# Packed copies of every fourth column of u for four projection chunks, and a later gather of cached keys

## What was changed

ACT makes two new tiles, `lane_hi` and `lane_lo` (each 128 partitions x 8 x 128), right after `h_tok`: copies of every fourth column of `u_hi` and `u_lo`, packed. `ka1`, `ka2`, `va1` and `va2` load their stationary operand from these. The two tiles lie where `key_b` lies later (in the memory of the dead `h`), so the gather of `key_b` moves: POOL now issues it after the five `lo_half` of `va1`, `va2`, `qa0`, `qa1`, `qa2`, and after a wait for the result of `va2`, the last reader of the copies.

```diff
     after = Placed(nc, h_at)
+    lane_hi = after("lane_hi", [P, KD, P], F32R)
+    lane_lo = after("lane_lo", [P, KD, P], F32R)
+    after = Placed(nc, h_at)
     key_b = after("key_b", [P, 2 * SMP, 512])
...
+            for c in ("va1", "va2", "qa0", "qa1", "qa2"):
+                lo_half(c)
             pool.wait_ge(idx_made, 1)
+
+            wait_full(pool, "va2")
             for x in range(2 * SMP):
                 gather(key_b, kb_pool, x, key_b_in)
-            for c in ("va1", "va2", "qa0", "qa1", "qa2"):
-                lo_half(c)
 
             wait_full(pool, "bo3")
...
+            act.wait_ge(u_made, 3 * KD)
+            act.activation(lane_hi[:], u_hi[:, :, LANE_COLS].bitcast(F32), ACT.Copy).then_inc(lane_made, 1)
+            act.activation(lane_lo[:], u_lo[:, :, LANE_COLS].bitcast(F32), ACT.Copy).then_inc(lane_made, 1)
             sigmoid(0)
...
+            def lane_values(chunk):
+
+                pe.wait_ge(lane_made, 2)
+                wait_split(chunk)
+                top, low = parts(chunk, KD)
+                out = begin(chunk)
+                for k in range(KD):
+                    mm = product(out[:, 0:CW], lane_hi[:, k, :], lane_lo[:, k, :], top[:, k, :], low[:, k, :],
+                                 k == 0, k == KD - 1)
+                end(mm, chunk)
...
             for g in range(2):
-                values(f"ka{g + 1}", f"ka{g + 1}", (LANE_COLS,))
+                lane_values(f"ka{g + 1}")
...
-            values("va1", "va1", (LANE_COLS,))
+            lane_values("va1")
...
-            values("va2", "va2", (LANE_COLS,))
+            lane_values("va2")
```

More of the change, by code:

```diff
@@ L343, in step_program @@
         ux_split = sem("ux_split")
+        lane_made = sem("lane_made")
         idx_made, qz_zero, qz_made = sem("idx_made"), sem("qz_zero"), sem("qz_made")
```

## The program it belongs to

```
h = h + 0.5 * post1(SwiGLU_1(pre1(h)))
u = rms(h, g_mix_pre)
qA kA vA qB kB vB gA gB = split(u @ w_in)
oA = dilated window attention, 3 groups (window, dilation) = (128,1), (512,4), (2048,16), 4 heads each,
     the groups merged by their softmax denominators
oB = stick-breaking attention, 8 heads:  w = sigmoid(z) * product over later keys of (1 - sigmoid(z))
h = h + post_m((sigmoid(gA) * (oA @ p_a) + sigmoid(gB) * (oB @ p_b)) @ w_o)
h = h + 0.5 * post2(SwiGLU_2(pre2(h)))
```

## Where the time went without the edit

| | before |
|---|---|
| median of 3 runs | 686.74 us |
| the profiled execution | 685.97 us |
| its span (first to last instruction, slowest core) | 684.1 us |
| spans of the 8 cores | 681.0 to 684.1 us |
| PE matmul busy | 654.2 us, 96% |
| PE weight loads busy | 528.3 us, 77% |
| DMA share, 599 to 667 us (slices 36 to 39 of the page's 40) | 0.9 or more |
| DVE, ACT, POOL busy | 418.5, 282.1, 245.1 us |
| mean granted clock of the 8 cores | 0.980 to 0.987 of full speed |

### One profiled run, no edit

How to read it: one execution, slowest core, us unless ns; L and a number is a source line. 1 busy time by engine, 2 the same in 40 slices (tenths; PEclk the granted TensorE clock), 3 DMA queues, 4 the chain that set the end, 5 groups by cost and what they waited for, 6 DMA issues and landing times.

```text
span 684.1 us, 8680 instructions; the slowest of 8 cores (681.0 to 684.1 us)
## 1 busy us (share of the span) xinstructions
PE 654.2 (96%) x3546; PEld 528.3 (77%) x3546; DVE 418.5 (61%) x508; ACT 282.1 (41%) x352; POOL 245.1 (36%) x127
## 2 busy tenths in 40 slices
PE   5999999999999999999999599999999989999995
PEld 4787888788878887878889599999996646556573
DVE  3596363635353535353544885875558667898885
ACT  4742212121212212121214454733366656877774
POOL 0676353544435353544435655545222000000000
PEclk7999999999999999999999899999999999999999
DMA  8973313223131313232211310445349998699991
GB/s 214 292 251 125 124 68 117 83 103 113 72 124 62 124 61 124 70 115 85 101 61 62 123 62 31 162 147 185 126 133 252 324 333 315 225 322 343 347 342 43
DMA packets 18803, 108.83 MB, mean 159 GB/s; under 512 B 3504, under 2 KB 4018, under 8 KB 6666
## 3 DMA queue, kind: packets, MB, share of 16 engines
q1 hardware_dynamic: 17980, 105.53, 46.0%
q0 software_dynamic: 640, 2.10, 0.9%
q10 hardware_dynamic: 144, 0.66, 0.3%
HBM read 107.32 MB, written 0.95 MB: 158 GB/s over the span
## 4 chain that ended last, share of the span: by engine, by line
PE 76%; DVE 14%; DMA 6%; DVEq 2%; ACT 1%; issue 1%; SPq 0%; ACTq 0%
PE bank L1360 24%; PE bank L1361 23%; PE bank L1362 23%; DMA raw<-w_stream 6%; DVE hid_lo L997 4%; DVE w_lo L944 2%; DVE h L1042 2%; DVEq L935 1%; DVE x_up L992 1%; DVE x_up L987 1%; DVE f L1010 1%; DVE hid_hi L995 1%; ACT w_hi L622 1%; DVE u_lo L951 1%; PE bank L1559 1%
## 5 line engine op out<-in xcount | busy, mean ns | idle before, releaser
L533 POOL TENSOR_TENSOR w_lo<-raw,w_hi 128x1024 fp32r<-128x1024 f32 x68 | 172.1, 2552 | 187.8 <-ACT w_hi L612 187.8
L1360 PE MATMUL bank<-u_hi,w_hi 128*128 128x512 f32 (+2 forms) x464 | 168.4, 363 | 7.1 <-DVE w_lo L412 6.8
L944 DVE TENSOR_TENSOR w_lo<-raw,w_hi 128x1024 fp32r<-128x1024 f32 x108 | 142.8, 1363 | 45.0 <-ACT w_hi L622 44.9
L1362 PE MATMUL bank<-u_hi,w_lo 128*128 128x512 f32 (+2 forms) x464 | 167.0, 360 | 0.0
L1361 PE MATMUL bank<-u_lo,w_hi 128*128 128x512 f32 (+2 forms) x464 | 167.0, 360 | 0.0
L622 ACT ACTIVATE w_hi<-raw 128x1024 fp32r<-128x1024 f32 x120 | 120.4, 1054 | 61.2 <-PE bank L1362 50.1
L612 ACT ACTIVATE w_hi<-raw 128x2048 fp32r<-128x2048 f32 x34 | 65.2, 1919 | 171.1 <-PE bank L1362 171.1
L1360 PEld LDWEIGHTS bank<-u_hi,w_hi 128*128 128x128 f32 x464 | 88.3, 190 | 20.8 <-DVE w_lo L412 7.0
L1361 PEld LDWEIGHTS bank<-u_lo,w_hi 128*128 128x128 f32 x464 | 88.4, 190 | 12.9 <-issue 0.2
L1362 PEld LDWEIGHTS bank<-u_hi,w_lo 128*128 128x128 f32 x464 | 88.2, 190 | 12.8
L1360 PE MATMUL bank<-hid_hi,w_hi 128*128 128x512 f32 (+1 forms) x192 | 73.6, 383 | 8.6 <-DVE f L1010 7.1
(11 more groups left out here) (234 smaller groups left out, 779.7 us busy)
## 6 DMA issues: line engine op xcount, KB each, us to landing
raw<-w_stream SPq DMA_DIRECT2D x94, 1024.0 KB, 7.2
h<-x_t SPq DMA_DIRECT2D x4, 512.0 KB, 10.4
raw<-w_stream SPq DMA_DIRECT2D x4, 256.0 KB, 10.2
raw<-w_stream SPq DMA_DIRECT2D x2, 512.0 KB, 11.2
bias_a<-bias_in ACTq DMA_DIRECT2D x1, 640.0 KB, 4.4
gain_rows<-gain_rows_in SPq DMA_DIRECT2D x1, 528.0 KB
key_a<-ka_cache SPq DMA_DIRECT2D x1, 416.0 KB, 6.7
y_o<-fo SPq DMA_DIRECT2D x2, 132.0 KB
```

What stands on the lines that cost most here:

```text
L533: done = pool.tensor_tensor(w_lo[:, i % HL, cols], w_raw(STREAM[i])[:, cols], w_hi[:, i % HL, cols].bitcast(F32), ALU.subtract)
L944: dve.tensor_tensor(w_lo[:, i % HL, cols], w_raw(c)[:, cols], w_hi[:, i % HL, cols].bitcast(F32), ALU.subtract).then_inc(low_made, 1)
L1360: pe.matmul(out, a_hi, x_hi, start=first, stop=False)
L1362: return pe.matmul(out, a_lo, x_hi, start=False, stop=last)
```

## Expected

PE, 76% of the last-ending chain, was taken to bound the kernel. Terms 11.2 - 0 - 0 - 0 us off the profiled 685.97 gave 674.8; the runs' median lies 0.77 higher, so 675.5, range 673.8 to 679.4.

## Timing with the edit

The kernel now needs 1.3% less time.

The changed kernel takes 677.51 us (median of 4 runs, 676.99 to 679.05) against 686.82 us of the kernel before, run beside it (median of 4, 686.39 to 688.05): a ratio of 0.987, 95% interval 0.9848 to 0.9891. The forecast was 675.5 us with a range of 673.8 to 679.4. So the sign and the range held, and 2.0 us of the forecast gain of 11.2 us are missing.

A forecast was written before the change was run, and what follows sets the result against it.

The forecast's parts named there:

- the likeliest case: Whole kernel: full 11.2 us gain at 675.5 us, own spread 673.8 to 677.2 for clock changes; chance 77%.
- rival B: DMA stream: the moved gather's 3.1 us are not absorbed and reach the end, 678.6 us; chance 8%.
- rival A: Sample scores: PE waits for keys landing after 14 to 19.7 us, losing 0.7 to 6.4, 676.2 to 681.9; chance 9%.
- The step length: PE, four lane chunks: 96 steps fall from 0.2367 to 0.1197 us with packed operands, gaining 11.2 us.
- Rival C: Lane chunks' weight loads: slow for another reason than distance, PE keeps 0.2367 us a step, 686.7 us; chance 3%.
- The chunks and tops behind: Later chunks' splitting behind the earlier PE: hides, `qa1` with 2.6 us to spare, `w_t` with about 0.4; cost 0.
- The copies on ACT: Ahead of ACT's first sigmoid: two strided copies, 2.5 us for both (bounds 2.0 and 8.2), cost nothing.
- The move of the gather: POOL's `key_b` gathers behind `qa2`: last issued 4.6 us later, landing in 11 of 13.3 us, nothing pushed; cost 0.
- SP and the loads: SP's wait for `va2` ends with PE, so loads from `g4` on come 11.2 us earlier, `g4` near 501.
- Rival D: Sample scores: keys land so late, from 24.5 us on, that the gain is gone; 689 us at 27; chance 3%.

The follow-up runs named there:

- The best version: Changed kernel with keys gathered early into `value_b`'s memory and the value gather held until `ss_b`: 673.04, 674.10, 673.51 us; ratio to before 0.9796 for the first two.

## Afterwards

### Why the prediction was right, and which term was mis-sized

The sign and the main term came as reasoned. The number is less of a success than the range makes it look: 677.5 lies outside the 673.8 to 677.2 of the likeliest case, and the range held because rival B and the nearer half of rival A had been taken in. What happened is A, and beside it a loss that no case had; that the two together stayed inside is in part luck.

**The step length: right.** 0.1167 us a step (0.12 forecast) and 188 ns a load, 11.2 to 11.4 us at `qa0` on all eight cores against 11.2. Rival C (no faster load) is out. The row and the rule named there go together: the Trainium skill (SBUF — State Buffer, Door 1: The DMA port swizzle) asks for two accesses in a 16-byte line, and 8 bytes are fast (196 ns) where 16 are slow (333 ns); its second statement, that 4 fp32 can be stridden for free, does not hold for these loads.

**The chunks and tops behind: right.** Nothing was lost between `ka1` and `qa0`, so `w_t` of head pair 2 hid as reckoned; and cores 4 to 7, which the late signal spared, still had 11.2 to 11.3 us at `ss_a`, so the split of `qa1` hid too.

**The copies on ACT: mis-sized, and free as said.** ACT of core 2 after:

```profile
446.31 2.12 ACT L788 ACTIVATE lane_hi<-u_hi 128x1024 fp32r<-128x1024 f32 x1
448.30 2.12 ACT L789 ACTIVATE lane_lo<-u_lo 128x1024 fp32r<-128x1024 f32 x1
...
457.77 1.07 ACT L628 ACTIVATE w_hi<-raw 128x1024 fp32r<-128x1024 f32 x1 [4.77 <-PE bank L1372]
```

2.12 us each, 4.1 both with the overlap, where 2.5 was taken: twice the price of an adjacent copy of that size, inside the bounds of 2.0 and 8.2. That is 0.8 us more than the idle 3.26 us ahead of the first sigmoid; behind the sigmoids ACT stands idle 4.77 us for want of PE, and the first turn comes at its old distance ahead of `ka1` on every core, so nothing came of it.

**The move of the gather: the step that failed.** "I take 11 ...: 0 cost" and "Nothing is pushed". On core 5 the margin was 13.3 - 11.0 = 2.3 us. It was eaten by two things. The landing took 13.8 us (+2.8). The 11 and "the longest gather seen" were read on core 1 alone; on core 4 of the same trace the gathers of `value_b` landed in

```profile
DMA to landing us min/median/max: 12.4/12.6/13.1
```

which would have left 0.2 us of the margin. Why it became 13.8 is not shown. The DMAs were no busier than in the row's place (share 0.88 to 1.02 from 500 to 516 us on core 5 after, 0.89 to 1.08 from 516 to 532 on core 1 before), and it was not the value gather behind it: with that one held back, core 2 still has 13.2 us (last gather issued at 501.53, PE goes on at 514.69). And the last of the four was issued 5.9 us behind the rest of `qa2`, not 4.6 (+1.3): the second and third gather took POOL 1.81 and 1.17 us in the new place, where the earlier trace rows have a median of 0.946. Together -2.3 + 2.8 + 1.3 = 1.8, and PE's wait is 1.90. This is rival A at its near end; it was given 9%, and in all four profiles of the changed kernel some cores show it. The prediction's own sign for it, PE idle ahead of the `key_b` matmuls by more than a microsecond, is in the trace.

Something was pushed as well. POOL's clear at 502.74 follows the last gather without a gap, where 6.08 us of idle stood before. On cores 2 and 5 the gather of `value_b` begins 10.6 us earlier against `ka1` than before, where PE is 11.4 earlier: it is 0.8 us late.

The second half of the loss was in none of the cases. The value gather had been held in view only as a thing that might be pushed. While it is issued, beside the first sample scores, PE's signal to DVE comes up to 3 us late in the first profile after; holding that gather back removes it. Where the gather isn't pushed (keys gathered early) the longest such wait was 1.3 us, against 2.0 here and 4.8 in a repeat; that the push makes it longer is suggested by this, and not shown.

By the medians of undisturbed cores the terms add up: the move +1.6, the packing 684.2 - 672.9 = 11.3 (11.2 forecast), together -9.7.

**SP and the loads: right.** The wait for `va2` fell from 11.6 us to 6.0, and `g4` went out at 503.12 on core 2 and 501.37 on core 5 (forecast near 501). **Rival B (the stream): not seen.** ACT's waits for loads in the last 60 us rose from a mean of 5.9 to 7.4 us over the cores (0.8 to 11.4 on single cores before), not by the 3 us named as its sign, and PE, which is behind the split, lost nothing of its lead there (8.55 to 8.99). **Rival D** needs a landing far beyond what the changed kernel has; when it is made that late, it is slower, as D says.

### What to carry to other kernels

Read a strided stationary operand's price from the distance between matmul starts, against the same matmul with adjacent columns in the same trace: that term held within 2% on every core. A DMA that is moved from an idle stretch to just ahead of its use needs as its price the longest landing that any core shows in that stretch (13.1 us before, against the 11.0 of one core), with room beyond it, and its issue time in the new place may be longer than in the old one. If memory forces such a move, look first whether two tiles can change places, so that the one needed first is fetched first: here that took away the late keys, and holding the other gather back until the scores were done took away the rest.

### What the runs showed of the hardware

Two things that I had not expected. PE's signal to DVE, 1.4 us in the kernel before, took 2.8 us on core 2 after (508.99 to 511.83), and waits for it of up to 4.8 us stood in one repeat (6.0 with eight gathers in a row), while POOL issued the gather of `value_b` (504.88 to 510.62 on that core). With that gather held back, the wait was absent from all 24 cores profiled. In every profile that has it, the cores that wait lie in one half of the chip's eight, 0 to 3 or 4 to 7, and which half changes from one execution to the next. Why a signal between two other engines is late beside a gather, whether the issue or the transfer does it, and what picks the half stay open.

And a short wait of PE can cost more than its length, though it does not always (core 5, above): after 2.6 us of idle in a stretch of 4, core 0 was granted 0.50, and `ss_b` took 1.28 us more than before (4.42 against 3.14); after 13 us of idle core 2 paid 2.4 us. The best version's median core gained 12.4 us, 1.1 more than the steps explain. Up to 0.4 of it, on cores 0 to 3, is the small delay that the kernel before already had there (on core 2 PE's wait at `ss_a` fell from 1.10 to 0.68 us). The rest, some 0.7 us, arises behind gate 1 (core 4 of the first of these profiles is 11.2 ahead at gate 1 and 12.9 at the end), and I have no cause for it.
